# Three weight buffers for the experts, and gathered rows turned by VectorE in squares of 32

## The chip, the cores and the metric

The kernel runs on one core of a Trainium2 chip. The metric is the time of one execution in device microseconds (us), as the median of several runs; lower is better. All arithmetic is in 32-bit floats. In the profile PE is TensorE's matmul (PEld its weight load), DVE is VectorE, ACT is ScalarE, POOL is GpSimd, SP is SyncE, which issues most DMA transfers; SPq is an engine's DMA queue as the trace shows it.

## What is computed

One layer of a decoder for 1024 prompt tokens and 32 sample tokens (1056 in all), each a row of 1024 floats. A mixer (gated spatial part and sparse attention) comes first, with a residual and a layer norm that give `x1`. What matters here is the second half: `h = x1 * (1 + scale2) + shift2` goes through a mixture of 32 experts, of which each token uses 2, and a second residual and layer norm end the layer:

```python
hid = jax.nn.silu(lax.ragged_dot(xs, w_gate, sizes)) * lax.ragged_dot(xs, w_up, sizes)
ys = lax.ragged_dot(hid, w_down, sizes) * wts[order][:, None]
f = jax.ops.segment_sum(ys, tok_s, num_segments=N)
x = layer_norm(DEEPNORM_ALPHA * x1 + gate2 * f, ln2_g, ln2_b)
```

An expert has `w_gate` and `w_up` (1024 x 512) and `w_down` (512 x 1024): 6 MB, 192 MB for all 32.

## The kernel before, in words

The work runs in stages, one `nc.Block` each, and a stage begins when every engine is through with the one before. Five matter here.

**The stage that makes x1 and h2** (L1418 to L1703) goes over nine tiles of tokens (eight of 128 prompt rows, one of 32 sample rows, in the order `DT`). For each tile VectorE makes `h2` (L1692), SP stores it to `h2_dram` (L1439) and loads the x rows of the tile after next (L1441), and POOL makes `x1` (L1602, L1604). For the prompt tiles `x1` is written into `mixT`, 33 KB a partition of SBUF that stay in use to the end; the sample tile's x1 goes to DRAM (L1444). For the last tile VectorE makes x1 itself (L1695, L1696).

**The routing stage** (L1795 to L1919) sorts the tokens by expert. It fills `tokens`, the lists of rows to gather, and orders the experts by load into slots 0 to 31. Meanwhile SP loads the weights of slots 0 and 1 (L1798 to L1803).

**The expert stage** (L2011 to L2299) is the subject. The slots have a fixed number of rows (`UNITS` times 32; the most loaded expert gets the widest slot), 2880 rows in all, cut into 23 blocks of 128 rows. `pieces()` (L54) cuts each slot into 57 pieces of 64 or 32 rows that don't cross a block: 33 of 64 and 24 of 32. Of the first 22 blocks, 11 hold two pieces of 64 rows and 11 hold three pieces, of which the last has 32 rows; of these, 4 end with two pieces of 32 and 7 run 32, 64, 32.

- POOL gathers the rows of a block from `h2_dram` into `xg`, two buffers (L2056), and scatters the results (L2061).
- TensorE turns a block (`turn`, L1984: eight transposes into PSUM; `turn_rows`, L2103), VectorE copies it to `xgT` (`turned`, L2212). This is done for block b after the first piece of block b - 1 (`turn_at`, L1928).
- For each piece TensorE makes the gate and up product (`gate_up`, L1991, matmul L1997), then the down product of the piece before (`products`, L2110, matmul L2007). So its order is gate_up(i), turn_rows at some i, products(i - 1).
- ScalarE takes silu of piece i (L2179). VectorE then, in this order: the product `hid` (L2265), its transposes into `hidT` (`hidden_turned`, L2235), the copy of a turned block at some i, and the eviction of piece i - 1 (`evict`, L2247: `gate_row`, L2232, and `yy`, L2233).
- SP loads the weights of slot s into buffer s % 2, in four parts, each after the part of slot s - 2 it replaces has been used (L2015 to L2025). After slot 2's weights it also loads the sample tile's x1, the vectors `ln2_g` and `ln2_b`, and eight small pieces of `gate2` (L2026 to L2032). At the end it waits for all scatters and loads the first four tiles of results (L2046 to L2050).

**The closing stage** (L2329 on) sums a token's two results on TensorE (L2363), adds the residual from `mixT` (L2404) and makes the layer norm (L2398, L2410).

A few lines show TensorE's order before the change:

```python
for i in range(N):
    pe.wait_ge(f_xe, 2 * (n + 1))
    ...
    ins = gate_up(xgT[:, n % 2, :, :], s % 2, bank[2 + i % 2], at % ROWS, m, h)
    ...
    if i in turn_at:
        turn_rows(turn_at[i])
    if i >= 1:
        products(i - 1)
```

Of the kernel before, what the change touches and what calls it, by code (L numbers as in the profile page):

```python
# [135 lines left out]
def step_kernel(nc, a, outs):  # L136
# [16 lines left out]
    x1_dram = nc.dram_tensor("x1_dram", (NS, D), F32).ap()  # L153
# [3 lines left out]
    with ExitStack() as keep, ExitStack() as tail:  # L157
# [15 lines left out]

        mixT = sb(keep, "mixT", [P, DC, TOK])
# [1152 lines left out]
        with ExitStack() as ctx:  # L1327
# [90 lines left out]
            with nc.Block() as block:  # L1418
                @block.sync
                def _(sp):  # L1420
# [7 lines left out]
                    for n, t in enumerate(DT):  # L1428
# [18 lines left out]
                    sp.wait_ge(d_sx, 16)  # L1447
# [258 lines left out]
        vec2 = {n: sb(keep, "v2" + n, [P, D]) for n in ("ln2_g", "ln2_b")}  # L1706
# [6 lines left out]
        gate2_s = sb(keep, "gate2_s", [NS, D])  # L1713
        g_gv = sem(keep, "g_gv")
        x1_s = sb(keep, "x1_s", [NS, D])
        g_x = sem(keep, "g_x")
        lists = sb(keep, "lists", [P, NCOL])
# [8 lines left out]
        wgu = sb(weights, "wgu", [P, 2, 2, DC, DE])  # L1726
        wd = sb(weights, "wd", [P, 2, DE // P, D])
# [5 lines left out]
        f_gu = [[sem(keep, f"f_gu{h}{b}") for b in range(2)] for h in range(2)]  # L1733
        f_dw = [[sem(keep, f"f_dw{h}{b}") for b in range(2)] for h in range(2)]
# [8 lines left out]
        def load_gate_up(sp, owner, b, h, done):  # L1743

            for i, view in enumerate((wg_v, wu_v)):
                src = view[bass.ds(owner, 1), :, 4 * h:4 * h + 4, :].rearrange("e p k n -> p (e k) n")
                sp.dma_start(wgu[:, b, i, 4 * h:4 * h + 4, :], src).then_inc(done, 16)  # L1747

        def load_down(sp, owner, b, h, done):
            src = wd_v[bass.ds(owner, 1), :, 2 * h:2 * h + 2, :].rearrange("e p k n -> p (e k) n")  # L1750
            sp.dma_start(wd[:, b, 2 * h:2 * h + 2, :], src).then_inc(done, 16)
# [170 lines left out]
        with ExitStack() as ctx:  # L1922
# [17 lines left out]
            f_sel = sem(ctx, "f_sel")  # L1940
            f_idx = sem(ctx, "f_idx")
# [49 lines left out]
            def gate_up(xT, b, out, at, m, h):  # L1991

                n = ROWS // m
                for k in range(4 * h, 4 * h + 4):
                    cols = wgu[:, b, :, k, :].rearrange("p i (q j n) -> p j i q n", q=KD, j=n)
# [5 lines left out]
            def down(b, out, m, h, t):  # L2001
# [3 lines left out]
                for k in range(2 * h, 2 * h + 2):  # L2005
                    for j in range(n):
                        last = nc.tensor.matmul(out[m * j:m * j + m, 0:w], hidT[:, t, k, 0:m], wd[:, b, k, w * j:w * j + w],  # L2007
# [3 lines left out]
            with nc.Block() as block:  # L2011
                @block.sync
                def _(sp):
                    n_extra = count_extras(sp)
                    for s in range(2, NE):  # L2015
                        b = s % 2
                        owner = sp.value_load(exi[0:1, s:s + 1], min_val=0, max_val=NE - 1)  # L2017
                        sp.wait_ge(f_freegu, s - 1)
                        load_gate_up(sp, owner, b, 0, f_gu[0][b])
                        sp.wait_ge(f_g, upto[s - 2])  # L2020
                        load_gate_up(sp, owner, b, 1, f_gu[1][b])
                        sp.wait_ge(f_freed, s - 1)
                        load_down(sp, owner, b, 0, f_dw[0][b])
                        sp.wait_ge(f_d, upto[s - 2])
                        load_down(sp, owner, b, 1, f_dw[1][b])  # L2025
                        if s == 2:  # L2026
                            sp.dma_start(x1_s[:, :], x1_dram).then_inc(g_x, 16)
                            for n in ("ln2_g", "ln2_b"):
                                sp.dma_start(vec2[n][:, :], a[n][0].partition_broadcast(P)).then_inc(g_v, 16)
                            for i in range(SEQS):  # L2030
                                sp.dma_start(gate2_s[i * DSEQ:(i + 1) * DSEQ, :],  # L2031
                                             mod_dram[1 + i, 5 * D:6 * D].partition_broadcast(DSEQ)).then_inc(g_gv, 16)  # L2032
# [16 lines left out]
                    for t in range(4):  # L2049
                        load_rows(sp, t)  # L2050

                @block.gpsimd
                def _(pool):
# [28 lines left out]
                    with pool.If(n_extra > 0):  # L2082
                        pool.wait_ge(f_tx, NB)
# [16 lines left out]
                def _(pe):  # L2100
                    n_extra = count_extras(pe)

                    def turn_rows(n):  # L2103

                        pe.wait_ge(f_x[n % 2], 16 * (n // 2 + 1))
                        if n >= 1:
                            pe.wait_ge(f_xe, 2 * n)
                        turn(xg[:, n % 2, :], n, bank[1], bank[7]).then_inc(f_tx, 1)

                    def products(i):  # L2110
# [5 lines left out]
                        for h in range(2):  # L2116
                            if first:
                                pe.wait_ge(f_dw[h][s % 2], 16 * (s // 2 + 1))
                            ins = down(s % 2, bank[4 + i % 2], m, h, i % 2)
# [5 lines left out]
                    turn_rows(0)  # L2125
                    for i in range(N):
                        s, at, m, first, last = PIECES[i]
                        n = block_of[i]
                        pe.wait_ge(f_xe, 2 * (n + 1))
                        if i >= 2:  # L2130
                            pe.wait_ge(f_h, i - 1)
                        for h in range(2):
                            if first:
                                pe.wait_ge(f_gu[h][s % 2], 32 * (s // 2 + 1))
                            ins = gate_up(xgT[:, n % 2, :, :], s % 2, bank[2 + i % 2], at % ROWS, m, h)
# [8 lines left out]
                        if i in turn_at:  # L2144
                            turn_rows(turn_at[i])
# [41 lines left out]
                def _(dve):  # L2187
# [71 lines left out]
                    turned(0)  # L2259
                    for i in range(N):  # L2260
# [11 lines left out]
                        if i in turn_at:  # L2272
                            turned(turn_at[i])
# [29 lines left out]
        with ExitStack() as ctx:  # L2303
# [9 lines left out]
            def x1_of(t):  # L2313
                return mixT[:, :, t * P:(t + 1) * P] if t < TILES else wide(x1_s[:, :])
# [14 lines left out]
            with nc.Block() as block:  # L2329
# [53 lines left out]
                def _(dve):  # L2383
                    v = nc.vector
                    dve.wait_ge(g_v, 32)
# [50 lines left out]
```

## Time and profile before

| what | value |
|---|---|
| median of 3 runs | 1375.13 us (1373.76 to 1377.23) |
| the profiled execution's own time | 1374.53 us |
| its span, first to last instruction | 1372.4 us |
| mean granted clock of TensorE over the span | 0.946 |
| busy: TensorE / VectorE / ScalarE / GpSimd | 1225.6 / 737.7 / 302.8 / 340.5 us |
| moved by DMA | 304.49 MB, mean 222 GB/s |

The span lies 2.1 us inside the profiled execution's own time. Busy time is an average over stages with different limits; a stage is read from its own stretch of the trace. The granted clock is a share of full speed, which TensorE has at 2.4 GHz; the lower level is 1.2 GHz, half of it.

### The profile page before, as it was taken

What the parts mean: (1) busy time and instruction counts of PE and PEld (TensorE: products, weight loads), DVE (VectorE), ACT (ScalarE), POOL (GpSimd) and SP (SyncE); (2) the same over time, 40 slices, a digit from 0 to 9 for tenths busy, and PEclk for the clock granted to TensorE, in tenths of its full rate; (3) what the DMA queues carried; (4) which work ended last, traced back from release to release, by engine and by line L of the source; (5) the groups of instructions that cost most, each with busy time, mean ns of one, the idle gap of its engine ahead of it and who ended that gap; (6) DMA issues with size and microseconds to landing.
All of it is one profiled execution on the core that took longest, in us unless ns stands there. A gap on an engine that the chain in (4) does not pass through costs nothing. (4 is left out here: it accounts for less than half of the span.)

```text
span 1372.4 us, 20118 instructions
## 1 busy us (share of the span) xinstructions
PE 1225.6 (89%) x7349; PEld 583.8 (43%) x7349; DVE 737.7 (54%) x1712; ACT 302.8 (22%) x674; POOL 340.5 (25%) x523
## 2 busy tenths in 40 slices
PE   4889999999999998899963689989989999989966
PEld 1653444444456665445533433434333433343422
DVE  0243988889436561899898332423334343323418
ACT  0343444451157664010100000000000000000015
POOL 0213755556910000323220111111111111111113
PEclk9999999999989999999985699999999999999978
DMA  9901222222213105532116899797999999999875
GB/s 353 333 32 49 91 70 69 69 69 70 69 32 82 54 2 128 179 98 95 45 39 252 312 387 418 291 413 271 418 418 411 401 417 415 374 417 414 328 285 206
DMA packets 84577, 304.49 MB, mean 222 GB/s; under 512 B 18576, under 2 KB 31068, under 8 KB 63964
## 3 DMA queue, kind: packets, MB, share of 16 engines
q1 hardware_dynamic: 75068, 268.72, 50.7%
q10 hardware_dynamic: 2304, 16.78, 3.6%
q0 software_dynamic: 7104, 17.67, 3.5%
q8 instruction: 61, 1.00, 0.3%
q14 instruction: 40, 0.33, 0.1%
HBM read 286.10 MB, written 23.22 MB: 225 GB/s over the span
## 5 line engine op out<-in xcount | busy, mean ns | idle before, releaser
L1997 PE MATMUL psum<-wgu,xgT 128*32 128x256 f32 (+1 forms) x2592 | 334.1, 482 | 30.0 <-DMA wgu<-in_w_up_dram 28.6
L708 PE MATMUL psum<-w_sb,mixT 128*128 128x512 f32 x512 | 227.0, 596 | 0.0
L1997 PEld LDWEIGHTS psum<-wgu,xgT 128*32 128x32 f32 (+1 forms) x2592 | 126.8, 124 | 230.2 <-issue 174.2
L2265 DVE TENSOR_TENSOR hid<-silu,psum 128x256 f32<-128x256 f32 (+1 forms) x57 | 20.8, 364 | 297.7 <-ACT silu L2179 297.7
L2007 PE MATMUL psum<-wd,hidT 128*32 128x256 f32 (+1 forms) x1296 | 166.3, 469 | 0.0
L708 PEld LDWEIGHTS psum<-w_sb,mixT 128*128 128x128 f32 x512 | 94.9, 190 | 120.4 <-issue 107.7
L2063 POOL DMA_INDIRECT ys_dram<-yy,rowidx x57 | 56.5, 991 | 356.8 <-DVE yy L2233 348.4
L2179 ACT ACTIVATE silu<-psum 128x256 f32<-128x256 f32 (+1 forms) x57 | 19.3, 338 | 530.1 <-PE psum L1997 530.1
L1519 PE MATMUL psum<-w_o,mixT 128*128 128x512 f32 x256 | 116.7, 611 | 1.1 <-PEq L1193 1.1
L1010 DVE TENSOR_SCALAR_CACHE_REDUCE above<-bias,cand 128x384 int8<-128x384 f32 (+3 forms) x128 | 108.3, 846 | 4.6
L2007 PEld LDWEIGHTS psum<-wd,hidT 128*32 128x32 f32 (+1 forms) x1296 | 59.2, 121 | 89.7 <-issue 73.5
L2245 DVE STREAM_TRANSPOSE hidT<-hid 32x128 f32<-32x128 f32 x264 | 79.9, 303 | 8.4
L1519 PEld LDWEIGHTS psum<-w_o,mixT 128*128 128x128 f32 x256 | 49.0, 196 | 58.6 <-issue 58.5
L2057 POOL DMA_INDIRECT xg<-h_dram,tokens x23 | 24.4, 1059 | 146.2 <-PE psum L1988 117.2
L2233 DVE TENSOR_TENSOR yy<-psum,gate_row 128x512 f32<-128x512 f32 (+1 forms) x57 | 33.0, 579 | 37.1 <-issue 28.5
L825 ACT ACTIVATE prob<-prob,nmin 128x128 f32<-128x128 f32 (+7 forms) x64 | 48.7, 766 | 0.0
L663 PE MATMUL psum<-w_idx,mixT 128*128 128x324 f32 (+1 forms) x144 | 43.2, 456 | 0.0
L630 PE MATMUL psum<-const,prob 128*128 128x128 f32 x288 | 41.8, 284 | 0.9 <-ACT qT L946 0.2
L768 PE MATMUL psum<-kT,qT 64*128 64x512 f32 (+3 forms) x192 | 41.1, 536 | 1.5 <-ACT qT L946 0.9
L2363 PE MATMUL psum<-y,diag 128*128 128x512 f32 (+1 forms) x72 | 32.9, 617 | 9.9 <-DMA y<-ys_dram 9.9
L1127 DVE CUSTOM_DVE_ANT_0 prob<-psum,bias 128x384 f32<-128x384 f32 (+4 forms) x40 | 31.3, 821 | 17.7 <-PE psum L768 17.6
L795 PE MATMUL psum<-pT,v_nat 128*64 128x256 f32 x288 | 38.0, 393 | 1.5 <-DVE mixT L1151 1.5
(399 smaller groups left out, 1513.2 us busy)
## 6 DMA issues: line engine op xcount, KB each, us to landing
wgu<-in_w_gate_dram SPq DMA_DIRECT2D x64, 1024.0 KB, 13.4
wgu<-in_w_up_dram SPq DMA_DIRECT2D x64, 1024.0 KB, 15.9
wd<-in_w_down_dram SPq DMA_DIRECT2D x64, 1024.0 KB, 13.1
ada_b<-in_w_ada_dram ACTq DMA_DIRECT2D x16, 1024.0 KB, 4.8
ada_a<-in_w_ada_dram SPq DMA_DIRECT2D x4, 2048.0 KB, 16.5
w_sb<-in_w_in_dram SPq DMA_DIRECT2D x4, 2048.0 KB, 9.9
y<-ys_dram SPq DMA_DIRECT2D x8, 1024.0 KB, 6.0
x_nat<-in_x_prompt_dram SPq DMA_DIRECT2D x8, 512.0 KB, 5.4
```

What stands on the lines that cost most here:

```text
L630: last = nc.tensor.transpose(bank[BTB[n % 3]][:, col:col + P], src, c("ident"))
L663: last = nc.tensor.matmul(bank[2 + n % 2][0:r, 0:IDX_W], mixT[:, k, t * P:t * P + r], w_idx[:, k, :], start=(k == 0), stop=(k == DC - 1))
L708: last = nc.tensor.matmul(bank[2 + n % 2], mixT[:, k, t * P:(t + 1) * P], w_sb[:, k, n0:n0 + 512], start=(k == 0), stop=(k == DC - 1))
L768: last = nc.tensor.matmul(psum[:, at0:at0 + w], qT[64 * b:64 * b + 64, t % 2, 2 * j + i, :], kT[64 * b:64 * b + 64, j, 512 * n:512 * n + w ...
L795: nc.tensor.matmul(bank[7][64 * b:64 * b + 64, 0:2 * P], v_nat[:, k, kv * HD:(kv + 1) * HD], pT[:, q % 2, b, k, :, :], start=(k == 0), sto ...
L825: s.activation(x, x, ACT.Exp, bias=nmin[:, e:e + 1], scale=-1.0, accum_out=den[:, e:e + 1]).then_inc(b_exp, 1)
L1010: then(v.tensor_scalar(above[:, 0:(t + 1) * P], score_of(t), cand[:, n:n + 1], 0.0, ALU.is_lt, ALU.add, accum_out=under[:, n:n + 1]))
L1519: last = nc.tensor.matmul(out[half], mixT[:, k, t * P:(t + 1) * P], w_o[:, k, half * 512:(half + 1) * 512], start=(k == 0), stop=(k == DC ...
L1997: last = nc.tensor.matmul(out[m * j:m * j + m, 0:8 * m], xT[:, k, at:at + m], cols[:, j, :, :, :], start=(k == 0), stop=(k == DC - 1))
L2007: last = nc.tensor.matmul(out[m * j:m * j + m, 0:w], hidT[:, t, k, 0:m], wd[:, b, k, w * j:w * j + w], start=(k == 0), stop=(k == KD - 1))
L2063: nc.gpsimd.indirect_dma_start(out=table, out_offset=bass.IndirectOffsetOnAxis(ap=rowidx[:, kind, col:col + 1].bitcast(U32), axis=0), in_= ...
L2245: v.transpose(dst, src[:, y, :, :]).then_inc(done, 1)
```

## The change

The weights get a third buffer: slot s uses buffer s % 3, and each part waits for the part of slot s - 3. The third buffer for gate and up lies where `mixT` was, so the residual rows `x1` can't stay there: every tile's x1 is now stored to DRAM in the stage that makes it, and the eight prompt tiles are loaded back (`x1_p`, at the same place) once slot 29 has made its last gate/up product. `ln2_g`, `ln2_b` and the sample rows of `gate2` lie over weight buffers and are loaded at the end of the expert stage, between the first row loads. Blocks from 1 on are no longer turned by TensorE: VectorE turns them by 16 transposes of 32 rows x 256 floats (32 features of each of 8 groups, read with a step of 8 floats) from `xg` straight into `xgT`, a share of them in each piece of the block before, between `hidden_turned` and `evict`. TensorE waits for all 16 (`f_xd`) ahead of each gate/up product. A gather of block n now waits for the squares of block n - 2 and goes out at the first piece of block n - 2, where it went out one block earlier.

```diff
                         if n + 2 < TA:
                             sp.dma_start(xr[0:rows(DT[n + 2]), n % 2, :], x_tile[DT[n + 2]]).then_inc(d_x[n % 2], 16)
-                        if t == TILES:
-                            sp.wait_ge(d_x1, n + 1)
-                            sp.dma_start(x1_dram, z[0:r, n % 2, :]).then_inc(d_sx, 16)
+                        sp.wait_ge(d_x1, n + 1)
+                        sp.dma_start(wide(x1_dram[t * P:t * P + r, :]), x1_of(t, r, n % 2)).then_inc(d_sx, 16)
...
-        wgu = sb(weights, "wgu", [P, 2, 2, DC, DE])
-        wd = sb(weights, "wd", [P, 2, DE // P, D])
+        wgu = [sb(weights, f"wgu{i}", [P, 2, DC, DE]) for i in range(2)]
+        wgu.append(nc.alloc_sbuf_tensor_at("wgu2", [P, 2, DC, DE], F32, offset=mix_at))
+        x1_p = nc.alloc_sbuf_tensor_at("x1_p", [P, TILES, D], F32, offset=mix_at)
+        wd = [sb(weights, f"wd{i}", [P, DE // P, D]) for i in range(3)]
...
                     for s in range(2, NE):
-                        b = s % 2
+                        b, old = s % 3, s - 3
                         owner = sp.value_load(exi[0:1, s:s + 1], min_val=0, max_val=NE - 1)
-                        sp.wait_ge(f_freegu, s - 1)
+                        if old >= 0:
+                            sp.wait_ge(f_freegu, old + 1)
                         load_gate_up(sp, owner, b, 0, f_gu[0][b])
...
                         if s == 2:
-                            sp.dma_start(x1_s[:, :], x1_dram).then_inc(g_x, 16)
-                            for n in ("ln2_g", "ln2_b"):
-                                sp.dma_start(vec2[n][:, :], a[n][0].partition_broadcast(P)).then_inc(g_v, 16)
-                            for i in range(SEQS):
...
+                            sp.dma_start(x1_s[:, :], x1_dram[SEQ:TOK, :]).then_inc(g_x, 16)
+                    sp.wait_ge(f_g, upto[NE - 3])
+                    for t in range(TILES):
+                        sp.dma_start(x1_p[:, t, :], x1_dram[t * P:(t + 1) * P, :]).then_inc(g_xp, 16)
...
                     sp.wait_ge(x_done, 1)
-                    for t in range(4):
-                        load_rows(sp, t)
+                    load_rows(sp, 0)
+                    load_rows(sp, 1)
+                    for n in ("ln2_g", "ln2_b"):
+                        sp.dma_start(vec2[n][:, :], a[n][0].partition_broadcast(P)).then_inc(g_v, 16)
+                    load_rows(sp, 2)
+                    load_rows(sp, 3)
+                    for i in range(SEQS):
...
-                        if i in turn_at and turn_at[i] + 2 < NB:
-                            n = turn_at[i] + 2
-                            pool.wait_ge(f_tx, n - 1)
+                        if i in turn_at and 3 <= turn_at[i] + 1 < NB:
+                            n = turn_at[i] + 1
+                            pool.wait_ge(f_xd, 16 * (n - 2))
                             gather(n % 2, n, f_x[n % 2])
...
                         n = block_of[i]
-                        pe.wait_ge(f_xe, 2 * (n + 1))
+                        if n == 0:
+                            pe.wait_ge(f_xe, 2)
+                        else:
+                            pe.wait_ge(f_xd, 16 * n)
...
-                        if i in turn_at:
-                            turn_rows(turn_at[i])
                         if i >= 1:
                             products(i - 1)
...
-                    def turned(n):
-
-                        dve.wait_ge(f_tx, n + 1)
-                        if n >= 2:
-                            dve.wait_ge(f_g, ends_of[n - 2] + 1)
-                        rows_turned(n % 2, f_xe)
+                    def squares(i):
+
+                        n = block_of[i] + 1
+                        mine = [j for j in range(N) if block_of[j] == n - 1]
+                        at = mine.index(i)
+                        share = range(16 * at // len(mine), 16 * (at + 1) // len(mine))
+                        if at == 0:
+                            dve.wait_ge(f_x[n % 2], 16 * (n // 2 + 1))
+                            if n >= 2:
+                                dve.wait_ge(f_g, ends_of[n - 2] + 1)
+                        for o in share:
+                            r0, m0 = 32 * (o // 4), 32 * (o % 4)
+                            src = xg[r0:r0 + 32, n % 2, DC * m0:DC * (m0 + 32)].rearrange("p (m k) -> p k m", k=DC)
+                            v.transpose(xgT[m0:m0 + 32, n % 2, :, r0:r0 + 32], src).then_inc(f_xd, 1)
...
                         hidden_turned(i % 2, PIECES[i][2], f_t)
                         if i == 0:
                             row_lists()
-                        if i in turn_at:
-                            turned(turn_at[i])
+                        if block_of[i] + 1 < NB:
+                            squares(i)
                         if i >= 1:
                             evict(i - 1)
```

## Rows read from the trace of the kernel before

**Rows 1.** Chain that ended last, by engine and line, in shares of the span.
```profile
PE psum L1997 18%; DMA wgu<-in_w_up_dram 10%; PE psum L2007 9%; PE psum L1988 1%; PE psum L2363 1%; SPq L1747 1%; DMA xg<-h_dram,tokens 1%; DVE mixT L2398 0%; DVE yo L2410 0%; DMA y<-ys_dram 0%; POOL rstd L2349 0%; DMA ys_dram<-yy,rowidx 0%; DVE mixT L2404 0%; SPq L2017 0%; SPq L2031 0%
```

**Rows 2.** Windows: us; PE, PEld, DVE, ACT, POOL busy (x); PEclk; DMA share; GB/s.
```profile
773.70:1316.30 542.60, 513.92 (x4078) 208.87 (x4078) 195.71 (x506) 19.29 (x57) 76.37 (x77) 0.98 0.95 382
1000.00:1150.00 150.00, 145.13 (x940) 55.05 (x938) 59.17 (x151) 5.32 (x15) 21.27 (x21) 0.99 1.01 412
```

**Rows 3.** TensorE's timeline in the expert stage: start us, duration us, engine, line, operation.
```profile
1046.00 1.16 PE L1988 MATMUL psum<-const,xg 128*128 128x128 f32 x8
1047.09 3.65 PE L2007 MATMUL psum<-wd,hidT 128*64 128x512 f32 x16
1050.57 7.04 PE L1997 MATMUL psum<-wgu,xgT 128*64 128x512 f32 x32
1057.44 3.60 PE L2007 MATMUL psum<-wd,hidT 128*64 128x512 f32 x16
1060.97 3.66 PE L1997 MATMUL psum<-wgu,xgT 128*32 128x256 f32 x64
1064.56 1.16 PE L1988 MATMUL psum<-const,xg 128*128 128x128 f32 x8
1076.10 1.93 PE L2007 MATMUL psum<-wd,hidT 128*32 128x256 f32 x32
1077.85 3.64 PE L1997 MATMUL psum<-wgu,xgT 128*32 128x256 f32 x64
```

**Rows 4.** Waits from 660 us on: total us, times, longest us.
```profile
PE psum L1997 <- DMA wgu<-in_w_up_dram: 28.6, 17, 4.4
```

**Rows 5.** TensorE's timeline behind three waits for weights (idle before in brackets).
```profile
824.65 3.65 PE L1997 MATMUL psum<-wgu,xgT 128*64 128x512 f32 x16 [1.97 <-DMA wgu<-in_w_up_dram]
909.93 5.13 PE L1997 MATMUL psum<-wgu,xgT 128*64 128x512 f32 x16 [2.86 <-DMA wgu<-in_w_up_dram]
1015.30 8.92 PE L1997 MATMUL psum<-wgu,xgT 128*64 128x512 f32 x32 [4.40 <-DMA wgu<-in_w_up_dram]
```

**Rows 6.** Window behind the wait of 4.40 us, columns as in rows 2.
```profile
1015.30:1019.30 4.00, 4.00 (x12) 1.53 (x14) 0.00 (x0) 0.00 (x0) 0.00 (x0) 0.57 0.99 412
```

**Rows 7.** VectorE's timeline behind a 64-row and a 32-row gate/up product.
```profile
1058.07 0.42 DVE L2265 TENSOR_TENSOR hid<-silu,psum 128x256 f32<-128x256 f32 x1 [5.81 <-ACT silu L2179]
1058.52 2.64 DVE L2245 STREAM_TRANSPOSE hidT<-hid 32x128 f32<-32x128 f32 x8
1061.20 0.55 DVE L2232 TENSOR_SCALAR gate_row<-gates,prompt_row,sample_row 128x512 f32<-128x512 f32 x1
1061.78 0.69 DVE L2233 TENSOR_TENSOR yy<-psum,gate_row 128x512 f32<-128x512 f32 x1
1065.01 0.29 DVE L2265 TENSOR_TENSOR hid<-silu,psum 128x128 f32<-128x128 f32 x1 [2.54 <-ACT silu L2179]
1065.33 0.31 DVE L2238 STREAM_TRANSPOSE hidT<-hid 128x128 f32<-128x128 f32 x1
```

**Rows 8.** VectorE's groups by form: busy us, mean ns of one, idle before.
```profile
L2245 DVE STREAM_TRANSPOSE hidT<-hid 32x128 f32<-32x128 f32 x264 | 79.9, 303 | 8.4
L2238 DVE STREAM_TRANSPOSE hidT<-hid 128x128 f32<-128x128 f32 x24 | 7.5, 312 | 0.8
L1402 DVE TENSOR_REDUCE el<-prod 128x8 f32<-128x32 f32 x9 | 1.9, 207 | 0.3
L2198 DVE TENSOR_REDUCE gsum<-gs 128x9 f32<-128x36 f32 x1 | 0.2, 193 | 1.4 <-PEq L1795 1.4
```

**Rows 9.** DMA issues: engine, count, KB each, median us from issue to landing.
```profile
xg<-h_dram,tokens POOLq DMA_INDIRECT x23, 7.6
h_dram<-h SPq DMA_DIRECT2D x8, 512.0 KB, 2.9
```

**Rows 10.** SP's timeline: the small loads of gate2 rows, and the first row loads.
```profile
792.43 2.72 SPq L2031 DMA_DIRECT2D gate_s<-mod_dram  x8
1321.18 1.96 SPq L1741 DMA_DIRECT2D y<-ys_dram  x4
```

More of the change, by code:

```diff
@@ L172, in step_kernel @@
         logit = sb(keep, "logit", [P, TILES + 1, NG + NE])
+        mix_at = -(-nc.sbuf_base // 32) * 32
         mixT = sb(keep, "mixT", [P, DC, TOK])
@@ L1705, in step_kernel @@
         tail.close()
-        vec2 = {n: sb(keep, "v2" + n, [P, D]) for n in ("ln2_g", "ln2_b")}
         g_v = sem(keep, "g_v")
@@ L1716, in step_kernel @@
         g_x = sem(keep, "g_x")
+        g_xp = sem(keep, "g_xp")
         lists = sb(keep, "lists", [P, NCOL])
@@ L1725, in step_kernel @@
         y12 = nc.alloc_sbuf_tensor_at("y12", [P, 4, 2, D], F32, offset=y_at)
-        wgu = sb(weights, "wgu", [P, 2, 2, DC, DE])
-        wd = sb(weights, "wd", [P, 2, DE // P, D])
+        wgu = [sb(weights, f"wgu{i}", [P, 2, DC, DE]) for i in range(2)]
+        wgu.append(nc.alloc_sbuf_tensor_at("wgu2", [P, 2, DC, DE], F32, offset=mix_at))
+        x1_p = nc.alloc_sbuf_tensor_at("x1_p", [P, TILES, D], F32, offset=mix_at)
+        wd = [sb(weights, f"wd{i}", [P, DE // P, D]) for i in range(3)]
+        vec2 = {n: nc.alloc_sbuf_tensor_at("v2" + n, [P, D], F32, offset=y_at + 4 * (i + 16) * KB) for i, n in enumerate(("ln2_g", "ln2_b"))}
+        gate2_s = nc.alloc_sbuf_tensor_at("gate2_s", [NS, D], F32, offset=y_at + 72 * KB)
         KD = DE // P
@@ L1732, in step_kernel @@
         wd_v = a["w_down"][0].rearrange("e (k p) n -> e p k n", k=KD)
-        f_gu = [[sem(keep, f"f_gu{h}{b}") for b in range(2)] for h in range(2)]
-        f_dw = [[sem(keep, f"f_dw{h}{b}") for b in range(2)] for h in range(2)]
+        f_gu = [[sem(keep, f"f_gu{h}{b}") for b in range(3)] for h in range(2)]
+        f_dw = [[sem(keep, f"f_dw{h}{b}") for b in range(3)] for h in range(2)]
         g_y = [sem(keep, f"g_y{i}") for i in range(4)]
@@ L1940, in step_kernel @@
             f_sel = sem(ctx, "f_sel")
+            f_xd = sem(ctx, "f_xd")
             f_idx = sem(ctx, "f_idx")
@@ L2006, in down @@
                     for j in range(n):
-                        last = nc.tensor.matmul(out[m * j:m * j + m, 0:w], hidT[:, t, k, 0:m], wd[:, b, k, w * j:w * j + w],
+                        last = nc.tensor.matmul(out[m * j:m * j + m, 0:w], hidT[:, t, k, 0:m], wd[b][:, k, w * j:w * j + w],
                                                 start=(k == 0), stop=(k == KD - 1))
@@ L2082, in _ @@
                     with pool.If(n_extra > 0):
-                        pool.wait_ge(f_tx, NB)
+                        pool.wait_ge(f_xd, 16 * (NB - 1))
                         gather(0, NB, x_x[0])
@@ L2117, in products @@
                             if first:
-                                pe.wait_ge(f_dw[h][s % 2], 16 * (s // 2 + 1))
-                            ins = down(s % 2, bank[4 + i % 2], m, h, i % 2)
+                                pe.wait_ge(f_dw[h][s % 3], 16 * (s // 3 + 1))
+                            ins = down(s % 3, bank[4 + i % 2], m, h, i % 2)
                             if h == 1:
@@ L2123, in products @@
                                 ins.then_inc(f_freed, 1)
-                    turn_rows(0)
+                    pe.wait_ge(f_x[0], 16)
+                    turn(xg[:, 0, :], 0, bank[1], bank[7]).then_inc(f_tx, 1)
                     for i in range(N):
@@ L2133, in _ @@
                             if first:
-                                pe.wait_ge(f_gu[h][s % 2], 32 * (s // 2 + 1))
-                            ins = gate_up(xgT[:, n % 2, :, :], s % 2, bank[2 + i % 2], at % ROWS, m, h)
+                                pe.wait_ge(f_gu[h][s % 3], 32 * (s // 3 + 1))
+                            ins = gate_up(xgT[:, n % 2, :, :], s % 3, bank[2 + i % 2], at % ROWS, m, h)
                             if h == 1:
@@ L2257, in evict @@
                         multiply().then_inc(f_y, 1)
-                    turned(0)
+                    dve.wait_ge(f_tx, 1)
+                    rows_turned(0, f_xe)
                     for i in range(N):
@@ L2313, in x1_of @@
             def x1_of(t):
[L2314 removed]
+                return wide(x1_p[:, t, :] if t < TILES else x1_s[:, :])
             rstd = sb(ctx, "rstd", [P, 3, 1])
@@ L2384, in _ @@
                     v = nc.vector
-                    dve.wait_ge(g_v, 32)
+                    dve.wait_ge(g_xp, 16 * TILES)
                     for t in range(TA + 2):
@@ L2396, in _ @@
                             r2, x2 = rows(t - 2), x1_of(t - 2)
+                            if t == 2:
+                                dve.wait_ge(g_v, 32)
                             dve.wait_ge(g_sq, t - 1)
```

29 lines of the change are left out of this document (13 added, 16 removed).

## The prediction, made before the change was run

> **What bounds the kernel now.** I read the chain that ended last first: its three largest entries are the gate/up products (L1997), waits for the up weights, and the down products (L2007) [rows 1]. So the expert stage is where a change can pay. The busy time by stretch [rows 2] says that this stage runs from 773.7 to 1316.3, 542.6 us, with TensorE (PE in the rows) busy 513.9 us of it at a granted clock of 0.98, and VectorE (DVE) busy 195.7 us. The DMA engines are at 95% over the stage, and at 101% and 412 GB/s in its middle 150 us. So TensorE is nearly full, the DMA is nearly full, and VectorE is two thirds idle.
>
> The timeline of TensorE [rows 3] gives the prices, each as the distance between two starts: turning a block costs 1047.09 - 1046.00 = 1.09 us, a gate/up product of a 64-row piece 6.87 (1050.57 to 1057.44), its down product 3.48 (1047.09 to 1050.57), a gate/up product of a 32-row piece 3.59 (1060.97 to 1064.56), its down product 1.75 (1076.10 to 1077.85). What TensorE loses to late weights is 28.6 us in 17 waits [rows 4], and more behind them: after waits of 2.86 and 4.40 us the next group ran slow (16 matmuls in 5.13 us where half of 6.87 is 3.44; 32 in 8.92 where 7.04 is usual), after one of 1.97 us it did not (3.65) [rows 5]. The reason stands in the clock: in the 4 us behind the wait of 4.40 the granted clock was 0.57 [rows 6], for the most part its lower level of 1.2 GHz. I read seven such slow groups in the stage's 17 waits, from 0.6 to 1.9 us too long each, 10 us together.
>
> **The change part by part.**
>
> *Three weight buffers.* Expert s waits for the end of s - 3 in place of s - 2, and expert 2 for nothing. The most it can give is all the weight waits: 28.6 us, 10 for the slow groups behind them, and 17 times some 0.15 us of broken overlap between groups (starts lie closer together than durations in [rows 3]), 3 us: 41. I take the whole 41, because the rest of the change slows TensorE and gives the DMA time. The DMA's own floor is 0.95 x 542.6 = 515 us [rows 2]; below that stage length no buffer helps.
>
> *Turning taken off TensorE.* 22 blocks at 1.09 us: 24 us less.
>
> *Turning on VectorE.* Each block is turned by 16 transposes of 32 partitions x 256 elements, out of xg read with a step of 8 floats. Nothing in the trace has this form. The nearest rows are the transposes of hid, 128 elements from contiguous rows: 0.303 and 0.312 us [rows 8], the first kind issued every 0.33 us (8 in 2.64 [rows 7]). The lower end: VectorE's product that fills hid shows that 128 more elements add 0.13 us (hid at 0.29 for 128 and 0.42 for 256 [rows 7]), so 0.31 + 0.13 = 0.44 us. A lower one still is 0.30, if all of a transpose were fixed cost; the slope speaks against it. For the step there is one pair of rows: a reduction of 32 elements read with the same step of 8 floats takes 207 ns, one of 36 contiguous elements 193 [rows 8]. At 1 ns an element the contiguous one of 32 would take 189, so the step costs 18 ns on 32 elements, 0.57 ns each, 0.14 us on 256. That gives 0.58 us, which I take, since it is the only row with this step. The upper end doubles the cost of every element: 0.44 + 0.26 = 0.70. With the 0.03 us between two transposes, T is 0.61 us, between 0.47 and 0.73.
>
> Two rules of the Trainium skill point to different ends. The Trainium skill's Vector Engine (DVE) Microarchitecture Reference, section 3.8 (The reshape front-end and per-opcode configuration), says that the transposing array sustains one element per cycle and lane; by that alone a square would take the 0.44 us and the total would be that of the second rival below. The Trainium skill's SBUF — State Buffer, section Specifications (TRN2), says that full speed needs at least two hits on each 16-byte line, which a step of 32 bytes never makes; it gives no size. The pair of reductions sides with the second.
>
> *Where the squares stand.* This decides the case. VectorE does a share of the squares of block n + 1 in each piece of block n, after the piece's hid and its transposes. TensorE waits for all 16 before the first gate/up of block n + 1, and that product stands ahead of the down product of the last piece. So between the end of the last gate/up of a block and the next gate/up, TensorE has only one down product (of the piece before) as cover, while VectorE has to do silu's wait, hid, the transposes and the last share of squares. Before, the block was turned a piece or two earlier and nothing waited.
>
> A 64-row gate/up ends at 1057.61 (1050.57 + 7.04 [rows 3]), and VectorE is through with hid and its transposes at 1061.20 [rows 7]: 3.59 us. For a 32-row piece it is 1064.63 to 1065.64 and a step of 0.03: 1.05 us. The tables in the code give 22 boundaries:
> - 11 blocks of two 64-row pieces: last share 8. Wait = 3.59 + 8T + 0.05 - 3.48 = 8T + 0.15.
> - 4 blocks of three pieces that end 32, 32: last share 6. Wait = 1.05 + 6T - 1.75 = 6T - 0.7.
> - 7 blocks of 32, 64, 32: VectorE is still at the 64-row piece (3.59 + 5T, then an eviction of 0.55 + 0.69 + 0.03) when the last one ends. From the end of the 64-row gate/up: 3.59 + 5T + 1.27 + 0.65 + 6T, less 1.75 + 3.59 + 3.48 on TensorE: 11T - 3.3.
>
> Sum: 88T + 1.7 + 24T - 2.8 + 77T - 23.1 = 189T - 24, which is 91 us at T = 0.61 (5.0, 3.0 and 3.4 us a wait), 65 at 0.47, 114 at 0.73. Each wait at T = 0.61 is longer than the 2.86 us after which a slow group came [rows 5]; I price that at 1.6 us, between the 1.7 and 1.9 of those two rows and smaller ones, times 22: 35 us.
>
> *The gathers* go out one block later, with about one block of lead (two 64-row pieces, 20.7 us); they land in 7.6 us [rows 9]. Nothing; if that cover were gone VectorE itself would stop, with hid queued behind the wait and TensorE behind hid.
>
> *Residual rows to DRAM and back.* Eight more stores in the stage before, on SP's queue behind a wait for POOL (the last for VectorE); behind that wait stand the next tile's h2 store and x load, due a tile later. The last store is issued some 2.5 us after the last h2 store, which lands in 2.9 us [rows 9]; VectorE's routing chain covers it. Nothing, at worst 3 us. The 4 MB come back behind the last weights while three pieces are left: nothing. At the end SP issues ten more transfers before the closing stage (the 8 small ones took 2.72 us, four row loads 1.96 [rows 10]); with the two broadcasts priced as two row loads, 1.0, that is 3.7 us more. It lies beside the landing of the first rows, so between nothing and 3.7 shows: I add 2 us. The same ten leave the early expert stage, where TensorE does not wait for them now.
>
> **Sum**, against the profiled execution (1374.5, 0.6 below the median of the runs): -41 - 24 + 91 + 35 + 2 = +63, so 1437 us. VectorE would be busy some 18 us of a 27 us block: not full, only late.
>
> **The rivals.**
>
> 1. *Squares are cheap and the gains stay* (the other side). Place: the same wait, at T = 0.33, the pitch of the shorter transposes. Waits 189 x 0.33 - 24 = 38; only the 11 two-piece ones (2.8 us) are long enough for the clock, 18. -41 - 24 + 38 + 18 + 2 = -7: 1367. It decides where the waits and their clock cost less than 63 us, at T below about 0.36. For it: transposes of 128 partitions hardly take longer than of 32. Against: the slope by elements. 8%.
>
> 2. *The step costs nothing*: T = 0.47, waits 65, the 11 long ones cost the clock 18 and the others, near 2 us, little: +20, 1395, or up to 1410 if those drop the clock too. 25%.
>
> 3. *The step doubles every element*: T = 0.73, waits 114 and a little more as VectorE gets late within a block, 35 for the clock: +88, 1463. 20%.
>
> 4. *The third buffer does not bring the weights earlier*, since the queue is at 101% already: the DMA floor of 515 us is far under a stage of some 600, so the weights would be in time even with two buffers. This changes who gets credit, not the sum. What is left, 7%, is for a late gather or a step past these ends.
>
> **How the numbers follow.** The forecast, 40%, is 1437. Cases 2 and 3 are in the range, with 5 us for the start (the first gather now meets expert 2's weights) and the store: 1390 to 1470. A measurement of this kernel tells about 0.3%, 4 us, from no change. Faster needs T under 0.35: 0.08. Same: 0.04. Slower: 0.88.
>
> **What would show it.** Right: 352 transposes of 32x256 at about 0.58 us; TensorE idle before L1997 for VectorE's xgT in 22 places of 3 to 5 us, 91 us in sum; no weight waits; the clock of the stage under 0.95; DMA share near 85%. Wrong: squares under 0.35 us, or waits for xgT of a few us in all; then the whole falls to rival 1. If the squares measure as expected and the time does not, the clock's 35 us is the term to look at.

## The result, and the profile after

The changed kernel takes 1456.24 us (median of 4 runs, 1452.13 to 1459.56) against 1374.45 for the kernel before beside it: a ratio of 1.0591, 95% interval 1.0556 to 1.0627. It is slower, by 81.8 us; the forecast was 1437 in a range of 1390 to 1470. The profiled execution of after took 1452.13 us with a span of 1449.8, that of before 1374.53 and 1372.4, so the two spans are 77.4 us apart; that execution of after was the fastest of its four, which is why the traces lie closer together than the medians.

The costliest groups of the page that answer to the change: the gate/up products are now L2001, the squares L2233.

```profile
L2001 PE MATMUL psum<-wgu,xgT 128*32 128x256 f32 (+1 forms) x2592 | 361.3, 515 | 101.2 <-DVE xgT L2233 99.8
L2233 DVE STREAM_TRANSPOSE xgT<-xg 32x256 f32<-32x256 f32 x352 | 222.2, 631 | 10.8
```

The first number behind the bar is busy time, then the mean of one in ns, then the idle time ahead. The 352 squares are there, and one takes 631 ns. TensorE stands idle for 101.2 us ahead of the gate/up products, nearly all of it because `xgT` isn't filled. TensorE's three largest waits from 660 us on follow, with the columns of [rows 4] (total us, times, longest us); the wait for `wgu` that [rows 4] shows is gone altogether:

```profile
PE psum L2001 <- DVE xgT L2233: 99.8, 22, 5.8
PE psum L1992 <- DMA xg<-h_dram,tokens: 13.4, 1, 13.4
PE psum L2380 <- PEq L2015: 11.1, 1, 11.1
```

The busy time by stretch, with the columns of [rows 2]: first the expert stage, then 4 us behind one of the 22 waits, then the 4.3 us after those.

```profile
773.70:1390.00 616.30, 516.36 (x3878) 192.11 (x3882) 389.19 (x814) 19.30 (x57) 75.90 (x76) 0.91 0.85 337
1046.70:1050.70 4.00, 3.99 (x12) 1.28 (x14) 1.23 (x2) 0.00 (x0) 1.66 (x2) 0.63 1.02 418
1050.70:1055.00 4.30, 4.30 (x22) 1.40 (x20) 0.00 (x0) 0.00 (x0) 0.36 (x1) 1.00 1.02 421
```

Against [rows 2] the stage is longer, TensorE is busy nearly as long as before (516.36 against 513.92, though the 24 us of turning are gone), the granted clock fell from 0.98 to 0.91 and the DMA share from 0.95 to 0.85. No engine and no queue is full: VectorE is busy 389 of 616 us. Behind the wait the clock is 0.63, so mostly at the lower of its two levels, 1.2 GHz, and back at 2.4 GHz 4 us later.

One block boundary in the timeline of all engines (weight loads and other lines left out):

```profile
1065.37 3.60 PE L2011 MATMUL psum<-wd,hidT 128*64 128x512 f32 x16
...
1065.58 0.38 ACT L2187 ACTIVATE silu<-psum 128x256 f32<-128x256 f32 x1 [9.92 <-PE psum L2001]
...
1066.00 0.42 DVE L2282 TENSOR_TENSOR hid<-silu,psum 128x256 f32<-128x256 f32 x1 [0.58 <-ACT silu L2187]
...
1066.45 2.64 DVE L2261 STREAM_TRANSPOSE hidT<-hid 32x128 f32<-32x128 f32 x8
...
1069.12 5.23 DVE L2233 STREAM_TRANSPOSE xgT<-xg 32x256 f32<-32x256 f32 x8
1074.39 0.55 DVE L2248 TENSOR_SCALAR gate_row<-gates,prompt_row,sample_row 128x512 f32<-128x512 f32 x1
...
1074.41 10.02 PE L2001 MATMUL psum<-wgu,xgT 128*64 128x512 f32 x32 [5.44 <-DVE xgT L2233]
```

TensorE has one down product (1065.37) as cover. In that time VectorE gets through `hid` and its transposes; the last eight squares begin at 1069.12, when the cover is all but used up, and last 5.23 us, 0.66 each with the space between. TensorE then waits 5.44 us, and its next product takes 10.02 us where 7.04 is usual [rows 3].

**Where the 77.4 us lie.** The stage's last product ends at 1391.49 (start 1387.86, 3.63 long) where it ended at 1316.26 before: 75.2 us. Between that and the end of the span 58.3 us pass against 56.1 before: 2.2 more. Inside the stage TensorE's idle time grew from 28.7 to some 99.9 us, +71, and its busy time by about 4: the turning left (-24), the seven slow groups behind weight waits left (-10), and 21 of the 22 groups behind the new waits are 1.3 to 2.9 us too long, 39.0 us in sum.

### The profile page after: what moved, and what is told of

Read it like the earlier page. It is cut to its first block and busy times, and to the rows that moved or that the text cites. A ratio compares the mean times of both kernels' runs of the same rounds, so it can differ in the third digit from the quotient of the medians.

```text
span 1449.8 us, 20068 instructions
## 1 busy us (share of the span) xinstructions
PE 1226.3 (85%) x7173; PEld 565.5 (39%) x7173; DVE 931.9 (64%) x2020; ACT 302.7 (21%) x674; POOL 340.4 (23%) x523
## 5 line engine op out<-in xcount | busy, mean ns | idle before, releaser
L2001 PE MATMUL psum<-wgu,xgT 128*32 128x256 f32 (+1 forms) x2592 | 361.3, 515 | 101.2 <-DVE xgT L2233 99.8
L2001 PEld LDWEIGHTS psum<-wgu,xgT 128*32 128x32 f32 (+1 forms) x2592 | 131.5, 133 | 326.6 <-issue 176.3
L2233 DVE STREAM_TRANSPOSE xgT<-xg 32x256 f32<-32x256 f32 x352 | 222.2, 631 | 10.8
L1519 PE MATMUL psum<-w_o,mixT 128*128 128x512 f32 x256 | 112.8, 595 | 1.1 <-PEq L1194 1.1
L2380 PE MATMUL psum<-y,diag 128*128 128x512 f32 (+1 forms) x72 | 33.9, 634 | 11.1 <-PEq L2015 11.1
L631 PE MATMUL psum<-const,prob 128*128 128x128 f32 x288 | 41.7, 284 | 1.0 <-ACT qT L947 0.2
L631 PEld LDWEIGHTS psum<-const,prob 128*128 128x128 f32 x288 | 31.6, 143 | 16.4 <-issue 8.0
## 6 DMA issues: line engine op xcount, KB each, us to landing
wd<-in_w_down_dram SPq DMA_DIRECT2D x64, 1024.0 KB, 11.4
```

The lines of the kernel that those rows point to most:

```text
L631: last = nc.tensor.transpose(bank[BTB[n % 3]][:, col:col + P], src, c("ident"))
L1519: last = nc.tensor.matmul(out[half], mixT[:, k, t * P:(t + 1) * P], w_o[:, k, half * 512:(half + 1) * 512], start=(k == 0), stop=(k == DC ...
L2001: last = nc.tensor.matmul(out[m * j:m * j + m, 0:8 * m], xT[:, k, at:at + m], cols[:, j, :, :, :], start=(k == 0), stop=(k == DC - 1))
L2233: v.transpose(xgT[m0:m0 + 32, n % 2, :, r0:r0 + 32], src).then_inc(f_xd, 1)
L2380: last = nc.tensor.matmul(bank[2 * (t % 4) + half][0:r, :], diag[0:r, k, t, 0:r], y12[0:r, t % 4, k, half * 512:(half + 1) * 512], start=( ...
```

## The experiments

Theory: TensorE loses its time at the 22 block boundaries, where the last share of squares stands between two gate/up products, once as a wait and once more as a low clock behind it. The rivals: the lost time comes with the buffers (the residual rows, the weights' queue), or with the later gather, or the squares load VectorE as a whole, or only the form of the squares is at fault. Each ratio is to the kernel before on the same chip; where two changed kernels from different chips are set side by side, the kernel before differs between those chips by up to 3.4 us (1374.45 to 1377.82).

### Each half of the change alone

The first kernel is after with the turning of before put back; the second is before with the squares, its two weight buffers and `mixT` left as they were. TensorE's waits and the gathers go with the turning: the first has the earlier gathers of before, the second the later ones of after. Of each edit only VectorE's part is shown.

```diff
-                        if block_of[i] + 1 < NB:
-                            squares(i)
+                        if i in turn_at:
+                            turned(turn_at[i])
```

> Three buffers and x1 through DRAM as in the changed kernel, but every block is turned by TensorE as before. If the loss comes from the squares alone, the buffers keep their gain: the expert stage can shrink by at most the 41 us of weight waits, and by the DMA's floor (0.95 x 542.6 = 515 us, from a start of the weights some 3 us earlier) by about 30. So 1374 - 30 + 2 for the closing stage = about 1346, range 1336 to 1356, with next to no waits for weights. Rival: with the queue at 101% a third buffer brings the weights no earlier: 1374 to 1380, waits for weights as before (28 us).

Measured: 1343.66 us, ratio 0.977 (0.9742 to 0.9797); and again, run beside other kernels below, 1345.12, ratio 0.978 (0.9756 to 0.9803).

> The kernel with buffers only once more, on the same chip as the one with the squares moved, since the two are to be told apart within one per cent: 1344 (1340 to 1348).

The stage of the first of them, in the columns of [rows 2], and its only wait of TensorE for `wgu`:

```profile
773.00:1283.00 510.00, 504.13 (x4086) 207.01 (x4084) 197.48 (x509) 19.34 (x57) 78.69 (x79) 0.99 1.01 408
```

```profile
PE psum L2001 <- DMA wgu<-in_w_up_dram: 0.2, 1, 0.2
```

The third buffer alone takes the weight waits from 28.6 us [rows 4] to 0.2 and gains some 33 us, with the residual rows going through DRAM as in after; so neither the buffers nor the residual rows cost the time. It leaves TensorE busy 504 of 510 us and the DMA at 1.01 in the same stretch: both are full at once.

The second half:

```diff
-                        if i in turn_at:
-                            turned(turn_at[i])
+                        if block_of[i] + 1 < NB:
+                            squares(i)
```

> Two weight buffers, x1 kept in SBUF, squares on VectorE as in the changed kernel. My rival 4 of the prediction (the weights would be in time even with two buffers): 1450 to 1460, 22 waits for xgT of some 100 us, weight waits under 5 us. Rival: the buffers still carry their share in the changed kernel: up to 41 us more, 1490 to 1500. A count by hand with the stage at 600 us lets some 14 us of weight waits come back, for experts with one short piece: 1465 to 1470 would be that.

Measured: 1457.55 us, ratio 1.0576 (1.0545 to 1.0607), the time of the whole change. Its waits of TensorE:

```profile
PE psum L1998 <- DVE xgT L2221: 99.0, 22, 5.8
...
PE psum L1998 <- DMA wgu<-in_w_up_dram: 2.8, 3, 1.3
```

So the squares, with the later gathers that belong to them, make the whole loss, and with them two buffers bring the weights almost in time already. (The gathers by themselves are cleared further down, by the kernel with the squares moved, which has the same ones.) The halves don't add up: -33 and +80 would give +47, and the change measures +82. What the third buffer is worth depends on how long TensorE takes over the stage: in some 616 us the weights come in time without it.

### What the squares cost by their form

The squares read 256 contiguous floats of a row instead of every eighth; the number, shape and place of the squares stay.

```diff
-src = xg[r0:r0 + 32, n % 2, DC * m0:DC * (m0 + 32)].rearrange("p (m k) -> p k m", k=DC)
+src = xg[r0:r0 + 32, n % 2, DC * m0:DC * (m0 + 32)].rearrange("p (k m) -> p k m", k=DC)
```

> The changed kernel with the squares read from contiguous elements (step 1 in place of 8); the features of blocks from 1 on reach the products in another order, so the experts' results are not the layer's, all else is the same work. If the step of 8 floats costs the difference between 0.63 us and the 0.44 of the slope by elements: squares of 0.44, pitch 0.47, waits 189 x 0.47 - 24 = 65 in place of 100, and the clock's cost between 18 and 35 in place of 39: 1456 - 35 - (4 to 21) = 1400 to 1417. Rival: the duration is that of the form, not of the step: squares stay at 0.63, 1456.

Measured: 1405.41 us, ratio 1.0223 (1.0191 to 1.0254). The squares' group and TensorE's wait in its profile:

```profile
L2233 DVE STREAM_TRANSPOSE xgT<-xg 32x256 f32<-32x256 f32 x352 | 153.2, 435 | 10.9
```

```profile
PE psum L2001 <- DVE xgT L2233: 60.9, 22, 3.9
```

A contiguous square takes 435 ns, one with the step 631: the step costs 196 ns on 256 elements, 0.77 ns each. That is 51 us of the whole time, but even squares without it, at the forecast's lower end, leave 61 us of waits and a kernel 2.2% slower than before (interval 1.9 to 2.5%). So the form alone is not the cause; whether the place is, the kernel with the squares moved tests below.

### What the clock costs

TensorE makes products that nothing reads ahead of each wait: five behind a 64-row piece, three behind a 32-row piece, each of which the trace shows as two matmuls. The wait itself stays where it was.

```diff
+                            if block_of[i - 1] != n:
+                                for q in range(DUMMY[2 if PIECES[i - 1][2] == 64 else 3]):
+                                    nc.tensor.matmul(bank[1][:, 0:512], c("ident"), const[:, 0:512], start=True, stop=True)
                             pe.wait_ge(f_xd, 16 * n)
```

> The changed kernel, and ahead of each wait for a block's squares TensorE makes products nobody reads (five 128x512 behind a 64-row piece, some 4.4 us, three behind a 32-row piece, 2.7 us), shorter than the waits of 5.4 to 5.8 and 3.3 to 3.5 us. If the slow groups behind the waits are TensorE's clock, which falls while it idles: the 21 slow groups go, 39 us less, 1456 - 39 = 1417 (range 1412 to 1425), granted clock of the stage 0.97 or more. Rival: the groups are slow because VectorE's writes to xgT or its eviction hold them: no change, 1456.

Measured: 1418.22 us, ratio 1.0297 (1.0265 to 1.0329). Its stage by stretch, and TensorE's timeline at one boundary:

```profile
773.00:1358.00 585.00, 561.17 (x4086) 217.21 (x4086) 391.59 (x817) 19.35 (x57) 77.18 (x77) 0.99 0.90 358
```

```profile
1052.92 3.60 PE L2012 MATMUL psum<-wd,hidT 128*64 128x512 f32 x16
1056.45 4.56 PE L2142 MATMUL psum<-const 128*128 128x512 f32 x10
1061.99 7.09 PE L2002 MATMUL psum<-wgu,xgT 128*64 128x512 f32 x32 [0.98 <-DVE xgT L2237]
```

The granted clock of the stage is 0.99, the product behind the wait takes 7.09 us, as do all the 64-row ones behind the 22 waits (the 32-row ones take their usual 3.66), and the time is 38 us shorter although no square stands earlier in VectorE's order. The 39 us that the trace of after shows as slow groups are thus the clock's, not a late operand's or a contended port's.

### The squares moved

The share of a piece now stands ahead of VectorE's wait for silu, and shares go by rows: 8 squares in a piece of 64 rows, 4 in one of 32. Both were changed at once, and no run has one without the other. The gathers stay those of after.

```diff
                         w = 4 * PIECES[i][2]
+                        if block_of[i] + 1 < NB:
+                            squares(i)
                         dve.wait_ge(f_s, i + 1)
...
-                        share = range(16 * at // len(mine), 16 * (at + 1) // len(mine))
+                        done_at = sum(PIECES[j][2] for j in mine[:at]) // 8
+                        share = range(done_at, done_at + PIECES[i][2] // 8)
...
-                        if block_of[i] + 1 < NB:
-                            squares(i)
                         if i >= 1:
                             evict(i - 1)
```

> The changed kernel with the squares moved: VectorE does a piece's share ahead of its wait for silu, beside TensorE's gate/up product, and a 64-row piece does 8, a 32-row piece 4. By the account of places (64-row piece: 3.59 + 8 x 0.66 + 1.27 = 10.1 us on VectorE against 10.35 on TensorE; 32-row piece: 1.05 + 4 x 0.66 + 0.9 = 4.6 against 5.34) all 22 waits go, under 10 us of waits for xgT remain. The stage then has 475 us of products against a DMA floor of some 515 to 525: if the DMA binds, the time is that of the kernel with buffers only, 1335 to 1346, with some 20 us of weight waits; if it does not, 24 us under it, about 1320. I expect the first. If the squares as such (their number, not their place) slow the stage, it stays above 1400.

> The kernel with the squares moved once more, beside the other: 1338 (1332 to 1340).

Measured: 1338.33 us, ratio 0.9734 (0.9711 to 0.9756), and 1338.15, ratio 0.9725 (0.9709 to 0.9742). The first profile's stage and groups:

```profile
773.00:1270.00 497.00, 479.97 (x3898) 186.63 (x3890) 388.49 (x815) 19.30 (x57) 76.41 (x76) 0.99 1.02 414
```

```profile
L2001 PE MATMUL psum<-wgu,xgT 128*32 128x256 f32 (+1 forms) x2592 | 326.0, 473 | 17.1 <-DMA wgu<-in_w_up_dram 13.5
L2234 DVE STREAM_TRANSPOSE xgT<-xg 32x256 f32<-32x256 f32 x352 | 223.3, 634 | 10.8 <-DMA xg<-h_dram,tokens 0.4
```

VectorE does the same 352 squares in the same 223 us and is busy 388 us, as in after. Yet the 22 waits for `xgT` are gone and TensorE waits for weights again (13.5 us), the gate/up products fall from 361 to 326 us and the whole is 118 us faster than after. So neither VectorE's load as a whole nor the later gather is the cause: VectorE was late, not full. This version is faster than both kernels. Beside the buffers alone, timed with it (1345.12), it gains 7 us, not the 24 us of turning it takes off TensorE.

### Why the 24 us of turning bring only 7

Three kernels with the moved squares: with two weight buffers and x1 in SBUF; with half of each gate and up weight loaded; with the x1 tiles loaded at the end instead of behind the last weights. The edits of the last two are shown against the kernel with the moved squares, of the last one only SP's part.

> Squares moved and shared by rows, but two weight buffers and x1 kept in SBUF. TensorE has 24 us less to do than before the change, and waits for weights as before or longer: if with two buffers the weights set the pace, nearly all of the 24 us turns into weight waits: 1365 to 1374, weight waits of 40 to 50 us. If they do not: 1350.

Measured: 1372.52 us, ratio 0.9976 (0.996 to 0.9991). TensorE's waits in the stage:

```profile
PE psum L1998 <- DMA wgu<-in_w_up_dram: 30.3, 14, 5.1
PE psum L1998 <- DVE xgT L2222: 11.4, 3, 5.9
```

The profile puts 11.4 us in three waits down to `xgT`, but they are waits for weights too. Each stands ahead of the second piece of a block, the first of its expert, whose squares were done: at the longest, which ends at 1163.62, that block needs 256 squares and 269 were done by 1163.00. What such a product waits for besides is its expert's weights. So 41.7 us of weight waits, as forecast, against 28.6 before: without the third buffer most of the time taken off TensorE comes back as waits and as the slow groups behind them. (The kernel with three buffers has one wait of this kind, 2.1 us, so its waits for weights are 15.6 us.) The third buffer is worth 34 us here and nothing in after.

```diff
-                src = view[bass.ds(owner, 1), :, 4 * h:4 * h + 4, :].rearrange("e p k n -> p (e k) n")
-                sp.dma_start(wgu[b][:, i, 4 * h:4 * h + 4, :], src).then_inc(done, 16)
+                src = view[bass.ds(owner, 1), :, 4 * h:4 * h + 2, :].rearrange("e p k n -> p (e k) n")
+                sp.dma_start(wgu[b][:, i, 4 * h:4 * h + 2, :], src).then_inc(done, 16)
...
-                    cols = wgu[b][:, :, k, :].rearrange("p i (q j n) -> p j i q n", q=KD, j=n)
+                    cols = wgu[b][:, :, 4 * h + k % 2, :].rearrange("p i (q j n) -> p j i q n", q=KD, j=n)
```

> The kernel with the squares moved, loading only half of each expert's gate and up weights (4 of 6 MB an expert; the products read the loaded half twice, so the experts' results are not the layer's). This takes the DMA's floor away: if the DMA is what holds the kernel with moved squares, the stage falls to its products, 475 us and a few: 1374 - 41 - 24 + 2 = about 1311 (1305 to 1320). If something else holds it, it stays where that kernel is.

Measured: 1314.03 us, ratio 0.9547 (0.9515 to 0.9578), 24 us under the same kernel with all bytes. Its stage:

```profile
773.00:1250.00 477.00, 473.59 (x3846) 185.69 (x3850) 388.52 (x811) 19.02 (x56) 76.40 (x76) 0.99 0.82 304
```

With the DMA at 0.82 TensorE is busy 473.6 of 477 us and waits for no weight. So it is the DMA that holds the version with moved squares, and that keeps the rest of the 24 us from showing.

```diff
-                    sp.wait_ge(f_g, upto[NE - 3])
-                    for t in range(TILES):
-                        sp.dma_start(x1_p[:, t, :], x1_dram[t * P:(t + 1) * P, :]).then_inc(g_xp, 16)
...
+            if t < TILES:
+                sp.dma_start(x1_p[:, t, :], x1_dram[t * P:(t + 1) * P, :]).then_inc(g_xp[t], 16)
```

> The kernel with the squares moved, and the 4 MB of residual rows loaded back tile by tile, each behind the result rows of its tile, in place of behind the last weights. In the kernel with moved squares 13.8 us pass from the last eviction to the first matmul of the closing stage, 9.3 before the change; if that is the last scatters and the first rows queueing beside the residual rows, some 4 us come back: 0.3% under the kernel with squares moved, about 1334. Against it the first residual tile now lands behind the first result rows, 1 to 2 us later than needed, and the closing stage moves 4 MB more: then no difference.

Measured: 1338.52 us, ratio 0.9726 (0.9705 to 0.9748), the same as 1338.15 beside it. TensorE's wait at the start of the closing stage is 13.8 us here and 13.7 with the x1 tiles loaded early:

```profile
PE psum L2381 <- PEq L2015: 13.7, 1, 13.7
```

The trace shows why nothing came of it. From the start of the last scatter to the first load of result rows 5.9 us pass with the x1 tiles loaded early (1275.25 to 1281.12) and 3.9 with them moved (1271.30 to 1275.22): the scatters do come through 2 us sooner. But four x1 tiles are now issued between the first row loads, and from the first of these to TensorE's first product it takes 8.6 us instead of 6.5. What else makes this start slower than in after goes with the load on the DMA: the kernel with fewer bytes, x1 tiles loaded early, has 2.3 us from the scatter to the rows and a wait of 11.1 us, as after has. Which transfers the scatter stands behind, no run separates.

## Why the prediction was right, point by point

**The bound.** TensorE and the DMA near full, VectorE with room: the two halves alone and the kernel with fewer bytes bear this out. The floor of 515 us for the stage was too high, since it was made from the mean share of 0.95. With three buffers and the squares moved the stage ran in 497 us at 414 GB/s; the middle 150 us of [rows 2] showed that rate (412) already. In after, with a stage of 616 us, this decided nothing.

**The buffers, -41.** In the sum this is right: no wait for gate and up weights is left and no slow group behind one. Rival 4 was right as to the credit: the kernel with two buffers and squares loses as little to weights. Alone the buffer gave 33 of the 41 us. The 3 us for broken overlap in the 41 were priced as a gain, but the 22 new waits break the overlap just as the 17 old ones did; the forecast has no term for that.

**Turning off TensorE, -24.** Its busy time bears it out: 513.9 - 24 - 10 + 39 = 519, against some 518 to the end of the stage.

**The squares, 0.58 us each: the mis-sized term.** One took 0.631, and T was 0.66 instead of 0.61. Without the step it takes 0.435, where the slope of `hid` gave 0.44. So the error is all in the step: the pair of reductions [rows 8] gave 0.57 ns an element, the transposes 0.77. The value lies between the forecast and rival 3, and so does the time: 1456 is nearer to that rival's 1463 than to 1437. With T = 0.66 and all else as forecast the sum would have been 1447. The rule of the Trainium skill's Vector Engine (DVE) Microarchitecture Reference, section 3.8, of one element a cycle, fits the contiguous square alone; SBUF — State Buffer, section Specifications (TRN2), which asks for two hits on a 16-byte line, agrees with the price of the step, for which it gives no size.

**The waits, 91 us.** 22 waits, 99.8 us. The formula with the measured T gives 189 x 0.66 - 24 = 100.7. Kind by kind it is less exact, and the trace of after says why. Of the blocks of two pieces four wait 5.44 to 5.46, as 8T + 0.15 = 5.43 says, but seven wait 5.78 to 5.81. These seven come behind a block that ended with 32 rows, and VectorE is still evicting that piece when silu of the last one is done, so its `hid` starts 0.38 to 0.40 us later (once silu ends at 817.97 and `hid` starts at 818.36, where 0.04 passes in the other four): VectorE late within a block, which the prediction named for rival 3 alone. The four blocks with two 32-row ends wait 3.32 (formula 3.26). The seven of 32, 64, 32 wait 3.45 to 3.47 where 11T - 3.3 = 3.96: the eviction that falls between the two shares is that of the block's first piece, of 32 rows, and takes 0.79 us (794.45 to 795.24), and the formula has the 1.27 of a 64-row one. That these two errors nearly cancel in the sum (7 x 0.35 against 7 x 0.5) is luck.

**The clock, 35 us.** 39.0 us in slow groups, and 38 us won back by filling the waits. The price of 1.6 us a wait was near (39.0 / 22 = 1.8); that waits of 3.3 us cost as much as those of 5.8 was assumed and holds roughly: on the mean the group behind one of the 11 waits of over 5 us is 2.0 us too long, behind one of the 11 shorter ones 1.5, and once a product behind 3.46 us took its usual 7.09. The Trainium skill's TensorE: Matmul & The Clock Gate, section HAM oscillation — how this bites in real kernels, warns that a TensorE which waits between its groups pays for the ramp each time, and advises to order the loop so that it stays busy; the filled waits and the moved squares agree, with a granted clock of 0.99 in both stages.

**The tail, +2.** It was 2.2. The eight small loads of `gate2` end at 1401.90 and TensorE starts at 1402.61:

```profile
1399.13 2.77 SPq L2062 DMA_DIRECT2D gate_s<-mod_dram  x8
```

**The start.** The first gather landed 10.3 us after its issue (760.17 to 770.48) instead of 6.9. It goes with the third buffer: 10.6 us in the kernel with the buffers alone, 8.0 in that with the squares alone. That expert 2's weights, now on the queues beside it, hold it up is likely but not shown; the DMA was busy in that stretch before the change too (a share of 0.95 to 1.07). That the first gate/up began at 773.83 all the same, against 773.7, is luck: the stages ahead finished 3.3 us earlier in this execution (the gather went out at 760.17 against 763.45, and in the two half kernels at 762.04 and 766.03).

With the measured sizes the sum is -41 - 24 + 99.8 + 39.0 + 2.2 = +76.0, against 77.4 between the two traces. 1.4 us stay unassigned. Without the 3 us of overlap it is +79.0, 1.6 too much; so the account closes within 2 us either way.

## What to carry to other kernels

Work moved to an idle engine is priced by where its last instruction stands between two products of the busy engine, not by the idle engine's share: here the same 223 us of squares cost 6% behind the wait for silu and nothing ahead of it, in shares that fit the pieces. A wait on TensorE can cost more than its length: here 21 of 22 waits of 3.3 to 5.8 us had a group at the lower clock behind them, 39 us on top of 99.8. Which engine a wait is put down to is worth checking against the code where two semaphores are waited for. And a saving counts only up to the next limit: a buffer worth 33 us alone was worth nothing once TensorE was slower, and 24 us off TensorE were worth 7 with the DMA full.

## What the runs showed of the hardware

- A transpose of 32 x 256 floats takes 435 ns from contiguous rows and 631 ns from rows read with a step of 8 floats. One of 32 x 128 takes 303 [rows 8], so each further contiguous element costs 1.0 ns (132 ns for 128), and the step adds 0.77 ns to each.
- Products that nobody reads, put into a wait, raised the stage's granted clock from 0.91 to 0.99 and paid for themselves: 38 us less, with the same squares at the same place.
- TensorE can be busy 504 of 510 us with the DMA at 1.01 of its engines' time beside it, at a granted clock of 0.99: neither slows the other in a way that these rows show.
